# A two-layer encoder trunk: the last down projection as three units of seven products

### What does this kernel compute?

```python
D_MODEL, SEQ, DEPTH, D_FF = 1024, 256, 2, 2816

def conv_gated_mlp(h, w_up, conv_w, conv_b, w_down):
    up = h @ w_up                       # (S, 2 * D_FF)
    conv = sum(pad[:, j:j + s] * conv_w[j] for j in range(CONV_W)) + conv_b
    a, b = jnp.split(conv, 2, axis=-1)
    return (jax.nn.gelu(a) * b) @ w_down  # (S, D_FF) @ (D_FF, D_MODEL)

def trunk(x, ...):
    for l in range(DEPTH):
        ...
        x = x + conv_gated_mlp(rmsnorm(x, g_ffn[l]), w_up[l], conv_w[l], conv_b[l], w_down[l])
    return rmsnorm(x, g_final)
```

### What was edited?

The 22 row blocks of `w_down` are taken in pairs: 11 pairs in three units of 4, 4 and 3 pairs (`GROUPS_OF`). In each unit the weights form a 2 x 2 block matrix (even or odd row block, left or right 512 columns), and so do the activations (request, even or odd row block). Seven block products with added and subtracted operands replace eight. The operands' sums and differences are formed by VectorE, and GpSimd forms one; ScalarE rounds them; the remainders of the weights are halved between VectorE (row blocks 0 and 1 of a unit) and GpSimd (the others). ScalarE copies a partial sum from one PSUM bank to another where it goes on in two results (`first_seed`, `second_seed`). After each unit the results are added to `y_t`. The residual is turned by TensorE (`turn_residual`, 32 transposes of 128 x 128) and added by VectorE. Cut to its core (the numbers that select waits are left as they are):

```diff
-OCH = [(0, 4), (4, 4), (8, 4), (12, 4), (16, 3), (19, 3)]
+LAST = DEPTH - 1
+GROUPS_OF = ((0, 4), (4, 4), (8, 3))
+NU = len(GROUPS_OF)
+A11, A12, S2, S1, S3, S4, A22 = range(7)
+NP = 7
+WIDE = 512
...
+    UA, UB, UC, UD = (0, 7), (1, 2), (4, 5), (3, 6)
+    U_BANKS = (UA, UA, UB, UD, UC, UB, UC)
...
     # GpSimd
+                def unit_lo(u, i):
+                    x, n = NP * u + i, GROUPS_OF[u][1]
+                    pool.wait_ge(u_hi_ok, x + 1)
+                    nc.gpsimd.tensor_tensor(u_lo[x % 2][:, 2:n, :], fw[w_at(u, i)][:, 2:n, :], f32(u_hi[x % 2][:, 2:n, :]),
+                                            ALU.subtract).then_inc(u_lo_pool, 1)
...
+                for x in range(NU * NP):
+                    u, i = x // NP, x % NP
+                    if x + 1 < NU * NP:
+                        unit_lo((x + 1) // NP, (x + 1) % NP)
+                    if i < 4:
+                        rest(u, (S1, S3, S4, A22)[i])
...
     # ScalarE
+            def unit_hi(u, i):
...
+                if x < 2:
+                    sc.wait_ge(block_done, 7 * (Z12, Z13)[x] + 7)
+                else:
+                    sc.wait_ge(u_done, u_count(0, x - 2))
+                nc.scalar.activation(u_hi[x % 2][:, 0:n, :], fw[f][:, 0:n, :], ACT.Copy).then_inc(u_hi_ok, 1)
...
+            def first_seed(u, t):
+                sc.wait_ge(u_done, u_count(u, 0, t))
...
+                nc.scalar.activation(bank[UB[t]][:, :], bank[UA[t]][:, :], ACT.Copy).then_inc(u_seeded, 1)
...
+        for t in (2, 3, 0, 1):
+            out_squares(1, t)
+        for t in range(2):
+            out_rms(t)
+            out_late(t)
+        for t in range(2, TOK):
+            out_squares(0, t)
+            if t == TOK - 1:
+                out_late(t - 1)
+            out_rms(t)
+        out_late(TOK - 1)
...
     # VectorE
+                for x in range(NU * NP):
+                    u, i = x // NP, x % NP
+                    if i == 0:
+                        if u > 1:
+                            out_sums(u - 1, C21)
+                        block_sum_of(u, 2)
+                    if i == 1:
+                        if u == 0:
+                            rest(0, S2)
+                        block_sum_of(u, 3)
+                    if i == 2:
+                        if u:
+                            out_sums(u, C11)
+                        block_sum_of(u, 4)
+                    if i == 3 and u:
+                        residual(2 * u - 2)
+                    if i == 4:
+                        for k in range(1, 5):
+                            if u + 1 < NU:
+                                operand_sum(u + 1, k)
+                            else:
+                                last_sum(k - 1)
+                    if i == 5:
+                        if u:
+                            residual(2 * u - 1)
+                            out_sums(u, C22)
+                        if u + 1 < NU:
+                            rest(u + 1, A11)
+                            rest(u + 1, A12)
+                    if i == 6:
+                        if u + 1 < NU:
+                            rest(u + 1, S2)
...
+                        if u:
+                            out_sums(u, C12)
+                    if x + 1 < NU * NP:
+                        unit_lo((x + 1) // NP, (x + 1) % NP)
+                    if i == 6 and u + 1 < NU:
+                        block_sum_of(u + 1, 1)
+                    if x == 1:
+                        for half in range(2):
+                            convolve(SZ - 1, half, half_out(SZ - 1, half))
+                        for half in range(2):
+                            multiply(SZ - 1, half)
...
     # TensorE
-        for g in range(2):
-            for c, (k0, n) in enumerate(OCH):
...
-                for t in range(TOK):
...
-                        nc.tensor.matmul(out[:, :], g_hi[:, k0 + k, cols], wide_hi[:, k, :], start=c + k == 0, stop=False)
-                        nc.tensor.matmul(out[:, :], g_lo[:, k0 + k, cols], wide_hi[:, k, :], start=False, stop=False)
-                        mm = nc.tensor.matmul(out[:, :], g_hi[:, k0 + k, cols], wide_lo[:, k, :], start=False, stop=last)
...
+            def high(t):
+                cols, out = slice(t * P, (t + 1) * P), bank[banks_of[t]][:, :]
+                bank_ready(t)
+                for k in range(n):
+                    nc.tensor.matmul(out, o_hi[i][:, k, cols], u_hi[x % 2][:, k, :], start=i == 0 and k == 0 or x == 3 and k == 0,
+                                     stop=False, skip_group_check=True)
+                    nc.tensor.matmul(out, o_rest(u, i)[:, k, cols], u_hi[x % 2][:, k, :], start=False, stop=False,
+                                     skip_group_check=True)
+
+            def low(t):
...
+                for k in range(n):
+                    mm = nc.tensor.matmul(out, o_hi[i][:, k, cols], u_lo[x % 2][:, k, :], start=False, stop=k == n - 1,
+                                          skip_group_check=True)
+                mm.then_inc(u_done, 1)
...
+            if i in (0, 2, 6):
+                for t in range(2):
+                    high(t)
+                    low(t)
+            else:
+                for t in range(2):
+                    high(t)
+                for t in range(2):
+                    low(t)
...
+        for u in range(NU):
+            for i in range(NP):
+                unit_product(u, i)
+                if u and i in (2, 4):
+                    turn_residual(2 * u - 2 + i // 4)
```

More of the change, by code:

```diff
@@ L223, in encoder_kernel @@
     s234 = [sb(f"s234_{i}", kb, [P, 12, P]) for i, kb in enumerate((66, 60, 167, 183))]
-    m5 = [sb(f"m5_{i}", 72 + i, [P, SEQ]) for i in range(2)]
+    m5 = [sb(f"m5_{i}", 205 + i, [P, SEQ]) for i in range(2)]
     a1_hi = [sb(f"a1_hi{i}", 16 + 8 * i, [P, 8, P], F32R) for i in range(2)]
@@ L242, in encoder_kernel @@
     bias_v = sb("bias_v", 187, [HEADS, 2 * SEQ])
[L243 to L248, removed]
+    fw = [sb(f"fw{i}", kb, [P, 4, WIDE]) for i, kb in enumerate((0, 8, 48, 56, 64, 72))]
+    u_hi = [sb(f"u_hi{i}", 16 + 8 * i, [P, 4, WIDE], F32R) for i in range(2)]
+    u_lo = [sb(f"u_lo{i}", 32 + 8 * i, [P, 4, WIDE], F32R) for i in range(2)]
+    o_hi = [sb(f"o_hi{j}", 87 + 4 * b, [P, 4, SEQ], F32R) for j, b in enumerate((0, 1, 4, 9, 5, 7, 8))]
+    s1_sum, s1_rest = sb("s1_sum", 95, [P, 4, SEQ]), sb("s1_rest", 95, [P, 4, SEQ], F32R)
+    s2_sum, s2_rest = sb("s2_sum", 99, [P, 4, SEQ]), sb("s2_rest", 99, [P, 4, SEQ], F32R)
+    s4_sum = [sb(f"s4_sum{i}", kb, [P, 4, SEQ]) for i, kb in enumerate((111, 127))]
+    s4_rest = [sb(f"s4_rest{i}", kb, [P, 4, SEQ], F32R) for i, kb in enumerate((111, 127))]
+    y_t = [sb(f"y_t{t}", kb, [P, D_MODEL]) for t, kb in enumerate((131, 195, 199, 203))]
+    gain_fin = sb("gain_fin", 56, [P, D_MODEL])
+    y_sq = sb("y_sq", 60, [P, WIDE])
+    y_ssq = sb("y_ssq", 62, [P, TOK, 2])
+    y_rms = sb("y_rms", 63, [P, TOK])
     banks = nc.alloc_psum_tensor("banks", [P, 8, 512], F32)
@@ L423, in s_temp, with b11_at, b21_at, t2_at @@
         return z + 2 if z < 2 else z % 2
+    def b11_at(u):
+        return (0, 3)[u % 2]
+    def b21_at(u):
+        return (1, 2)[u % 2]
+    def t2_at(u):
+        return (2, 1)[u % 2]
+    B22_AT, B12_AT = 4, 5
+    def b1_in(u):
+        return 16 * (u // 2 + 1)
+    def b2_in(u):
+        return 16 * (u + 1)
+    def w_at(u, i):
+        return (b11_at(u), b21_at(u), t2_at(u), b11_at(u), B12_AT, B22_AT, b21_at(u))[i]
+    def u_count(u, i, t=1):
+        return 2 * (NP * u + i) + t + 1
+    def sum_count(u, k):
+        return 4 * u + k
+    def g_block(tensor, u, half, req):
+        t0, n = GROUPS_OF[u]
+        return tensor[:, :, :].rearrange("p (t two) n -> p t two n", two=2)[:, t0:t0 + n, half, SEQ * req:SEQ * (req + 1)]
+    def o_source(u, j):
+        n = GROUPS_OF[u][1]
+        if j in (A11, A12, S3, A22):
+            return g_block(g_f32, u, *{A11: (0, 0), A12: (1, 0), S3: (0, 1), A22: (1, 1)}[j])
+        return {S1: s1_sum, S2: s2_sum, S4: s4_sum[u % 2]}[j][:, 0:n, :]
+    def o_rest(u, j):
+        n = GROUPS_OF[u][1]
+        if j in (A11, A12, S3, A22):
+            return g_block(g_lo, u, *{A11: (0, 0), A12: (1, 0), S3: (0, 1), A22: (1, 1)}[j])
+        return {S1: s1_rest, S2: s2_rest, S4: s4_rest[u % 2]}[j][:, 0:n, :]
+    C11, C22, C12, C21 = range(4)
+    def part_of(which, t):
+        return ((1, t, 0, c11_ok), (4, 2 + t, 1, c22_ok), (5, t, 1, c12_ok), (6, 2 + t, 0, c21_ok))[which]
+    def y_cols(half):
+        return slice(WIDE * half, WIDE * (half + 1))
     def moved_n(l, h):
@@ L588, in _, with load_block @@
-        sp.wait_ge(g_lo_ok, DEPTH * FT)
+                def load_block(u, row, col):
+                    t0, n = GROUPS_OF[u]
+                    f = ((b11_at(u), B12_AT), (b21_at(u), B22_AT))[row][col]
+                    rows = w_down[l].rearrange("(t two p) c -> two p t c", two=2, p=P)[row]
```

(281 more changed lines are left out.)

117 lines of the change are left out of this document (70 added, 47 removed).

### What does the profiler show before the change?

How to read it: one execution, slowest core, us unless ns; L and a number is a source line. 1 busy time by engine, 2 the same in 40 slices (tenths; PEclk the granted TensorE clock), 3 DMA queues, 4 the chain that set the end, 5 groups by cost and what they waited for, 6 DMA issues and landing times.

```text
span 1681.6 us, 24045 instructions
## 1 busy us (share of the span) xinstructions
PE 1673.0 (99%) x8873; PEld 1445.6 (86%) x8873; DVE 1004.9 (60%) x1640; ACT 832.6 (50%) x1509; POOL 805.6 (48%) x808
## 2 busy tenths in 40 slices
PE   9999999999999999999999999999999999999998
PEld 7888888888888899988888888888888888999886
DVE  4778876533338967661246788755333489666642
ACT  4676754222245566662255667432223555667322
POOL 3444332433354788854344334334333547888432
PEclk9999999999999999999999999999999999999999
DMA  7422223233333333342352222322342423333422
GB/s 253 136 76 76 76 97 105 75 100 112 129 135 100 101 101 101 102 162 94 97 197 82 94 76 76 101 97 78 100 150 85 142 98 101 101 101 101 163 95 82
DMA packets 147319, 182.77 MB, mean 109 GB/s; under 512 B 3040, under 2 KB 130706, under 8 KB 146194
## 3 DMA queue, kind: packets, MB, share of 16 engines
q1 hardware_dynamic: 147090, 181.35, 32.6%
q10 hardware_dynamic: 128, 0.09, 0.0%
HBM read 170.92 MB, written 10.50 MB: 108 GB/s over the span
## 4 chain that ended last, share of the span: by engine, by line
PE 98%; ACT 0%; DVE 0%; POOL 0%; issue 0%; ACTq 0%; POOLq 0%
PE banks L1852 19%; PE banks L1853 19%; PE banks L1854 19%; PE banks L2088 6%; PE banks L2093 5%; PE banks L2089 5%; PE banks L1887 3%; PE banks L1888 3%; PE banks L1889 3%; PE banks L2167 2%; PE banks L2169 2%; PE banks L2168 2%; PE banks L1916 2%; PE banks L1943 2%; PE banks L2018 1%; PE banks L1927 1%
## 5 line engine op out<-in xcount | busy, mean ns | idle before, releaser
L630 POOL TENSOR_TENSOR w_lo<-raw,w_hi 128x256 fp32r<-128x256 f32 x636 | 514.2, 843 | 784.9 <-ACT w_hi L732 784.9
L1852 PE MATMUL banks<-xg_hi,w_hi 128*128 128x512 f32 x896 | 350.2, 391 | 0.0
L1853 PE MATMUL banks<-xg_lo,w_hi 128*128 128x512 f32 x896 | 349.1, 390 | 0.0
L1854 PE MATMUL banks<-xg_hi,w_lo 128*128 128x512 f32 x896 | 348.7, 389 | 0.0
L1279 DVE TENSOR_TENSOR w_lo<-raw,w_hi 128x768 fp32r<-128x768 f32 (+2 forms) x118 | 100.9, 855 | 175.0 <-ACT w_hi L731 174.8
L1854 PEld LDWEIGHTS banks<-xg_hi,w_lo 128*128 128x128 f32 x896 | 168.2, 188 | 35.5
L1852 PEld LDWEIGHTS banks<-xg_hi,w_hi 128*128 128x128 f32 x896 | 168.4, 188 | 33.8 <-issue 0.2
L1853 PEld LDWEIGHTS banks<-xg_lo,w_hi 128*128 128x128 f32 x896 | 168.4, 188 | 33.5 <-issue 0.2
L731 ACT ACTIVATE w_hi<-raw 128x768 fp32r<-128x768 f32 (+2 forms) x119 | 87.4, 735 | 173.4 <-PE banks L1854 87.9
L732 ACT ACTIVATE w_hi<-raw 128x1280 fp32r<-128x1280 f32 (+3 forms) x119 | 158.8, 1335 | 0.0
L673 POOL TENSOR_TENSOR a_lo<-raw,a_hi 128x1024 fp32r<-128x1024 f32 (+1 forms) x56 | 104.9, 1874 | 40.2 <-ACT a_hi L1042 40.2
(11 more groups left out here) (239 smaller groups left out, 3845.2 us busy)
## 6 DMA issues: line engine op xcount, KB each, us to landing
raw<-in_w_in SPq DMA_DIRECT2D x55, 1024.0 KB, 5.1
raw<-in_w_up SPq DMA_DIRECT2D x44, 1024.0 KB, 5.1
raw<-in_w_br SPq DMA_DIRECT2D x16, 1024.0 KB, 5.0
raw<-in_w_down SPq DMA_DIRECT2D x12, 1024.0 KB, 5.1
x_spill<-x_res SPq DMA_DIRECT2D x4, 2048.0 KB, 7.4
x_res<-x_spill SPq DMA_DIRECT2D x4, 2048.0 KB, 9.5
raw<-in_w_out SPq DMA_DIRECT2D x8, 1024.0 KB, 5.1
raw<-in_w_down SPq DMA_DIRECT2D x8, 896.0 KB, 4.7
```

Source lines behind the costliest of these rows:

```text
L630: last = nc.gpsimd.tensor_tensor(w_lo[p_][:, k, :], raw[p_][:, k, :], f32(w_hi[p_][:, k, :]), ALU.subtract)
L1852: nc.tensor.matmul(out, w_hi[w][:, k, cols], x_hi[:, a, :], start=first and k == 0, stop=False)
L1853: nc.tensor.matmul(out, w_hi[w][:, k, cols], x_lo[:, a, :], start=False, stop=False)
L1854: mm = nc.tensor.matmul(out, w_lo[w][:, k, cols], x_hi[:, a, :], start=False, stop=last and k == kt - 1)
```

### How fast was the old version?

| | before |
|---|---|
| median of 3 runs | 1682.71 us (1682.61 to 1686.61) |
| profiled execution, span | 1681.6 us |
| TensorE matmul busy | 1673.0 us (99%), 8,873 matmuls |
| VectorE busy | 1004.9 us (60%) |
| ScalarE busy | 832.6 us (50%) |
| GpSimd busy | 805.6 us (48%) |
| granted TensorE clock | 9 or more tenths in all 40 slices |

### Did it help?

The edit cost 1.5% of the run time.

| | before | after |
|---|---|---|
| median | 1682.74 us | 1707.97 us (1707.33 to 1712.85, 4 runs) |
| ratio | 1 | 1.015, 95% interval 1.0131 to 1.0168 |
| profiled span | 1681.6 us | 1706.2 us |
| TensorE matmuls | 8,873 | 8,839 |

What follows compares the result with a forecast made beforehand. TensorE, never idle in the last 119 us before the change, was taken as the bound: 1682.7 - 15.0 (matmuls) + 3.5 (transposes) + 2.0 (stalls) + 1.9 (end) = 1675.1 us; predicted 1675.3 us, range 1671.5 to 1680.5.

Steps and rivals of the forecast that it cites:

- both fit, barely: Last down projection: VectorE's 35 us in a 38 us unit, GpSimd's 4.8 of 5.4 us per product, keep up with TensorE.
- term of 2 us for stalls: Last down projection: 2 us added for stalls, with VectorE and GpSimd taken to keep up barely.
- The row that misled: Profile before: VectorE weight remainders of 1,024 elements at 1.32 us, seven in the middle unit counted as 9.2 us.
- Fewer matmuls: Last down projection: 462 matmuls instead of 528, the 66 fewer at 0.227 us each worth 15.0 us.
- Transposes: Residual: 32 transposes move from VectorE to TensorE; eight cost about 0.8 us, so 32 about 3.5 us, estimated high.
- The end: After the last matmul: 6.6 us before, 1.9 us more as ScalarE reaches the third tile late.
- VectorE and GpSimd fall behind in every product: Strongest way to slower: each of 21 products loses about 0.9 us more, giving 1694 us; slower by over 0.3%: chance 0.04.

### Why was the prediction wrong?

The forecast was 1675.3 us, down from 1682.7; the time was 1707.97, 32.7 us above the forecast.

- **Main cause.** VectorE's instructions with two inputs in SBUF and GpSimd's subtractions do not run at the same time here. In the last stage of the changed kernel a VectorE subtraction of 1,024 elements took 1.2 us alone and 3.4 beside one of GpSimd, and GpSimd's took 2.4 us alone and 3.4 or 4.4 beside VectorE's. TensorE waited for VectorE's late results. With nearly all of GpSimd's subtractions cut to 8 columns, and the count of matmuls and VectorE's instructions kept, VectorE's busy time in this stage fell from 139.4 to 98.6 us, no wait for a weight remainder was left, and the kernel took 1678.8 us; with all subtractions on VectorE it took 1690.5 us, and with more of them on GpSimd 1721.9.
- **The step that failed** is "both fit, barely": the prediction put VectorE at 35 us of a 38 us unit and GpSimd at 4.8 of 5.4 us per product, and took these as two lists that run side by side. They are one, as far as VectorE's instructions have both inputs in SBUF. Over the whole stage these add up to about 77 us at undisturbed durations (weights: 21 x 1.23 + 7 x 2.29 + 4 x 1.76; operands: 14 x 1.22 + 7 x 0.96; 4 for the rest), and GpSimd's to about 74 (14 x 2.4, 7 x 1.29, 8 x 2.4, 4 x 1.84 and 4.8 estimated for one of 2,048): 151 us together, and from the first of them to the last matmul 148 us passed, in which, by the two engines' timelines, at least one of them had such an instruction under way for 141. The exclusion is thus nearly whole but not quite: 1.2 and 2.4 us side by side took 3.4, not 3.6. The prediction's term of 2 us for stalls measured 23.2 us of idling and 9.4 of slower matmuls, 32.6 together; some 29 of these went when GpSimd's subtractions were cut.
- **The row that misled** was the mean of 1,319 ns for VectorE's 1,024-element subtractions before. It mixes those that had their turn at once (1.25 us at 1551.35, while a GpSimd instruction of 256 elements that began at 1551.47 took 1.73 us instead of about 0.7) with some that waited for GpSimd (1.76 us at 1558.66, where GpSimd had begun at 1558.06), and so it shows neither the cost alone nor the cost of a meeting. Before, the last down projection left both engines mostly idle (VectorE busy 55 and GpSimd 40 of 119 us), so their meetings cost TensorE nothing: it was busy for all of the 119 us.
- **The Trainium skill** has this rule, in "SBUF — State Buffer" (SBUF: two separate sides): the port pair that the two engines share is a lock, held for a whole instruction, and a VectorE instruction with two SBUF inputs and a GpSimd instruction that reads SBUF exclude each other. By that rule VectorE waits out one GpSimd instruction, and the 1.2 and 3.4 us of the trace agree with it.
- **Slower matmuls were left out.** The changed kernel and the one with GpSimd's work cut have the same matmuls; TensorE was idle 19.5 us longer in the former, and busy 9.4 us longer. After waits of 3.8 to 5.2 us its matmuls started 0.43 us apart instead of 0.23 (after the one that ended at 1581.7 the granted clock was 0.50 of full speed, the lower level of 1.2 GHz), so about a third of the 29 us is clock. That the idling brought the lower level on is read from the order in the trace; it wasn't tried apart from the waits.
- **Fewer matmuls, right.** 66 x 0.227 = 15.0 us. With GpSimd's work cut, the kernel ran 4.2 us faster than before (1678.77 against 1682.98 us in those runs, ratio 0.9972), and 15.0 less 3.2 for the transposes, 2.6 for the end and 3.7 more idle time at the start of the stage comes to 5.5. The 3.7 us are the other part of the stalls, which GpSimd's cut didn't remove: waits of 1.6, 1.0 and 1.1 us at the last up-projection block and the first new product.
- **Transposes, right.** Eight of them held up the next matmul by 0.8 us (1613.83 to 1614.62 with GpSimd's work cut), 3.2 us for 32; forecast 3.5.
- **The end, right in kind.** From the end of the last matmul to the end of the span: 6.5 us before, 9.0 after, so 2.5 us more; forecast 1.9.
- Together for the profiled executions: -15.0 + 3.2 + 23.2 (idle, less 0.2 before) + 9.4 (clock) + 2.5 = 23.3 us, of 24.6 measured between the spans; 1.3 us stay unexplained.
- The prediction did name the losing side, "VectorE and GpSimd fall behind in every product", at 0.9 us in each of 21 products, but with a chance of 0.04 for all times slower by over 0.3%, and without the mechanism. Even that case, at 1694 us, was 14 us short.

### What carries over to other kernels?

Count VectorE's instructions with both inputs in SBUF and GpSimd's work as one list, not two, and compare the sum with the time that TensorE gives them. VectorE's additions with an operand in PSUM can stay out of that list: GpSimd didn't slow them. In such a list GpSimd is the dearer of the two (2.4 us against 1.2 for 1,024 elements), so sharing pays only while the sum fits; that last is reasoned from the durations, not tried. Here the sum didn't fit, and giving VectorE all of it brought this kernel from 1708.0 to 1690.5 us, still slower than the 1682.7 before the change. Read the durations of such instructions one by one, since a group's mean mixes the free ones with the blocked; and add the matmuls at the lower clock to the price of a wait of TensorE.

### What was not expected of the hardware?

- An engine that does more is faster: VectorE with all subtractions, GpSimd's included, was busy 125.3 us; with half of the weight remainders, beside GpSimd, 139.4.
- Additions of VectorE with one operand in PSUM took 0.69 us beside GpSimd (16 of them, mean 686 ns) and as long without it (mean 688): only those with both inputs in SBUF were held up.
- A short GpSimd subtraction is cheap alone and dear beside VectorE: cut from 1,024 elements to 16, it took 0.91 us on average, but 0.22 where VectorE was adding from PSUM, and 1.79 where a VectorE subtraction of 2,048 elements had begun at 1567.82. Most of the 0.91 us is waiting for VectorE.

```profile
1568.40 1.79 POOL L800 TENSOR_TENSOR u_lo<-fw,u_hi 128x16 fp32r<-128x16 f32 x1 [2.72 <-ACT u_hi L1220]
1572.56 0.22 POOL L800 TENSOR_TENSOR u_lo<-fw,u_hi 128x16 fp32r<-128x16 f32 x1 [1.18 <-ACT u_hi L1220]
```
